# Down weights of an expert quad laid with four neighbouring rows on a partition

### Which function is being tuned?

```python
SEQ, DEPTH, D_MODEL = 256, 2, 1024
N_GROUPS, EXPERTS_PER_GROUP, TOP_K_EXPERTS = 4, 8, 2     # 32 experts
EXPERT_FF = 512
...
    def expert_block(args):
        xb, e = args
        return (jax.nn.silu(xb @ w_gate[e]) * (xb @ w_up[e])) @ w_down[e]
...
def reference(x, ...):
    for l in range(DEPTH):
        mix = hybrid_mixer(x, w_in[l], w_ret_o[l], w_dsa_o[l], w_out[l])
        h = layer_norm(DEEPNORM_ALPHA * x + mix, ln1_g[l], ln1_b[l])
        ffn = hierarchical_moe(h, ..., w_gate[l], w_up[l], w_down[l])
        x = layer_norm(DEEPNORM_ALPHA * h + ffn, ln2_g[l], ln2_b[l])
    return x
```

### What does the change do?

Row p + 128 j of a down matrix lay on partition p; now row 4 p + j does. A half, two rows of 4 KB on each partition, is one run of 8 KB in memory instead of two of 4 KB. The rows of `hidT` follow the same order, so the four transposes of `hid` read every fourth column from j on, instead of 128 neighbouring ones. The down loads are issued by the same statement as the gate and up loads. The matmuls, their operands' sizes and their order stay.

```diff
@@ -295,7 +295,7 @@
-        down_v = w_down.rearrange("l e (j p) n -> (l e) p j n", p=P)
+        down_v = w_down.rearrange("l e (p j) n -> (l e) p (j n)", p=P)
@@ -313,15 +313,9 @@
             def load(e, u, tiles, landed):
                 stage, half, n = u // (2 * QUAD), u // QUAD % 2, u % QUAD
                 v = (gate_v, up_v, down_v)[stage][bass.ds(e + n, 1)]
-                if stage < 2:
-                    sp.dma_start(tiles[u],
-                                 v[:, :, half * UNIT:(half + 1) * UNIT].rearrange("a p n -> p (a n)")
-                                 ).then_inc(landed[u], 16)
-                else:
-                    j = FC // 2
-                    sp.dma_start(tiles[u].rearrange("p (j n) -> p j n", j=j),
-                                 v[:, :, half * j:(half + 1) * j, :].rearrange("a p j n -> p (a j) n")
-                                 ).then_inc(landed[u], 16)
+                sp.dma_start(tiles[u],
+                             v[:, :, half * UNIT:(half + 1) * UNIT].rearrange("a p n -> p (a n)")
+                             ).then_inc(landed[u], 16)
@@ -593,7 +587,7 @@
                 for j in range(FC):
                     mm = nc.tensor.transpose(bank_g[:, j * P:(j + 1) * P],
-                                             hid[:, j * P:(j + 1) * P], ident)
+                                             hid[:, j:FF:FC], ident)
```

### Where does the old version spend its time?

One profiled execution on the slowest core, in us unless ns is written; L12 is line 12 of the kernel. 1 busy time (PEld: TensorE's weight loads), 2 busy tenths in 40 slices (PEclk: granted clock), 3 DMA queues, 4 the chain that ended last, 5 costly groups with the idle time before them and its releaser, 6 DMA issues. The chain is left out here.

```text
span 1872.3 us, 19677 instructions
## 1 busy us (share of the span) xinstructions
PE 1483.2 (79%) x7164; PEld 880.7 (47%) x7164; DVE 546.6 (29%) x1169; ACT 307.6 (16%) x338; POOL 0.2 (0%) x4
## 2 busy tenths in 40 slices
PE   6899999985777567756688999999767775676765
PEld 6688876434333133322377788754353332233312
DVE  3786472013111000100257864710221010001103
ACT  2235440000000000000032363300001000000000
POOL 0000000000000000000000000000000000000000
PEclk9999999995987887888879999999969888888878
DMA  5453347544899999999733444384349999999993
GB/s 195 152 180 135 135 154 273 206 156 157 361 417 417 420 418 417 417 418 420 271 114 133 159 163 152 136 302 172 135 170 420 416 416 418 421 416 417 416 420 149
DMA packets 138633, 527.19 MB, mean 282 GB/s; under 512 B 14033, under 2 KB 16081, under 8 KB 105681
## 3 DMA queue, kind: packets, MB, share of 16 engines
q1 hardware_dynamic: 136432, 519.96, 70.4%
q10 hardware_dynamic: 2144, 6.48, 1.0%
HBM read 525.36 MB, written 1.05 MB: 281 GB/s over the span
## 5 line engine op out<-in xcount | busy, mean ns | idle before, releaser
L558 PE MATMUL psum<-ring,qk 128*32 128x512 f32 x2976 | 459.8, 760 | 256.6 <-PEq L550 256.5
L558 PEld LDWEIGHTS psum<-ring,qk 128*32 128x32 f32 x2976 | 123.7, 135 | 563.1 <-issue 562.9
L429 PE MATMUL psum<-w_high,x_high 128*128 128x512 f32 (+2 forms) x672 | 270.3, 402 | 22.2 <-PEq L426 22.0
L429 PE MATMUL psum<-w_low,x_high 128*128 128x512 f32 (+2 forms) x672 | 264.0, 393 | 0.0
L429 PE MATMUL psum<-w_high,x_low 128*128 128x512 f32 (+2 forms) x672 | 263.7, 392 | 0.0
L1002 DVE TENSOR_TENSOR w_low<-ring,w_high 128x2048 fp32r<-128x2048 f32 (+2 forms) x84 | 177.1, 2150 | 43.7 <-DVEq L1001 43.7
L429 PEld LDWEIGHTS psum<-w_high,x_high 128*128 128x128 f32 x672 | 133.1, 198 | 54.7 <-issue 29.6
L748 ACT ACTIVATE w_high<-ring 128x2048 fp32r<-128x2048 f32 (+2 forms) x84 | 146.7, 1796 | 70.7 <-ACTq L746 69.2
L1161 DVE TENSOR_TENSOR qk<-psum,qk 128x512 f32<-128x512 f32 x16 | 11.1, 691 | 481.0 <-DVEq L1160 481.0
L542 PEld LDWEIGHTS psum<-aqT,h 128*128 128x128 f32 x576 | 138.6, 335 | 16.2 <-issue 16.2
L429 PEld LDWEIGHTS psum<-w_high,x_low 128*128 128x128 f32 x672 | 132.7, 197 | 27.9
(11 more groups left out here) (158 smaller groups left out, 824.6 us busy)
## 6 DMA issues: line engine op xcount, KB each, us to landing
ring<-in_w_gate_dram SPq DMA_DIRECT2D x124, 1024.0 KB, 16.0
ring<-in_w_up_dram SPq DMA_DIRECT2D x124, 1024.0 KB, 19.9
ring<-in_w_down_dram SPq DMA_DIRECT2D x124, 1024.0 KB, 18.4
ring<-in_w_in_dram SPq DMA_DIRECT2D x38, 2048.0 KB, 8.1
ring<-in_w_ret_o_dram SPq DMA_DIRECT2D x8, 2048.0 KB, 17.7
ring<-in_w_dsa_o_dram SPq DMA_DIRECT2D x4, 2048.0 KB, 8.0
ring<-in_w_out_dram SPq DMA_DIRECT2D x4, 2048.0 KB, 15.1
rg<-in_w_gate_dram SPq DMA_DIRECT2D x4, 1024.0 KB, 6.4
```

Of the source, the lines that this page charges most:

```text
L429: mm = nc.tensor.matmul(ps[:, t, 0:w], a, b[:, k, :], start=(k == 0 and m == 0), stop=(k == KC - 1 and m == 2))
L558: mm = nc.tensor.matmul(bank[s, :], lhs[:, c, s], w[:, k, n * NB:(n + 1) * NB], start=(c == 0), stop=(c == chunks - 1))
```

### What were the times without the change?

| | before |
|---|---|
| time, median of 3 runs | 1874.75 us |
| profiled execution: its time, its span | 1874.21 us, 1872.3 us |
| TensorE matmul busy | 1483.2 us (79%) |
| VectorE busy, ScalarE busy | 546.6 us (29%), 307.6 us (16%) |
| mean granted TensorE clock | 0.882 of full |
| DMA packets in all; under 8 KB | 138633; 105681 |
| DMA moved | 527.19 MB, mean 282 GB/s |
| gate, up, down loads into the ring: time from issue to landing | 16.0, 19.9, 18.4 us (medians, 1 MB each) |

### What did the forecast say?

The prediction took the expert stage as bound by its weight stream: 1874.75 us, less 7.6 us for 27 faster down halves, plus 0.8 us for strided transposes, gave 1868.0 us, range 1865.0 to 1873.0 us.

### Did it help?

New time over old: 0.9975, so close to no change.

The changed kernel takes 1870.04 us against 1874.89 us, medians of 15 executions each; the ratio is 0.9975, with a 95% interval of 0.9967 to 0.9983. The profiled execution took 1870.04 us, its span is 1868.3 us (before: 1872.3 us).

The account below looks back on a forecast made before the run.

Parts of the forecast that it names:

- The expert stage runs at the pace of its weight stream, and a down half costs 0.28 us more than a gate or up half of the same bytes: Expert stage: TensorE waits on weight loads before every gate and up half; down half 10.23 us, gate or up 9.95 us.
- The packets cost it, not the place of the down halves beside the gather and the transposes: Down loads: two 4 KB runs double the packets; rival, TensorE's gather and transposes slow them, 1875.6 us (within 0.2%: 0.17).
- 27 down halves on the path, 7.6 us: Both layers' expert stages: down halves ahead of each layer's last wait save 0.28 us each, 7.6 us in all.
- The one and a half halves of each first quad: First quad of each layer: about one and a half down halves counted among the 27, at 0.28 us each.
- The transposes of every fourth column cost 0.4 us a quad, 0.8 us on the path: Strided transposes at the gather's price: 1.0 us for four instead of 0.60, showing only in each layer's last quad.
- Nothing else moves: Rest of the kernel: the sum holds only the 7.6 us gain and 0.8 us cost, no term for other stages.

### Why was the prediction right, and where a step of it was off?

It foresaw 1868.0 us, 6.75 us less than before, within 1865.0 to 1873.0 us, and a kernel faster by over 0.2%. The measured 1870.04 us lie in the range, and the kernel is faster (ratio 0.9975, 0.9967 to 0.9983; the interval reaches a little inside 0.2%).

In what follows a half is four loads of 1 MB, half of the gate, up or down weights of one quad of experts, and the gather is the group of matmuls that fetches the next quad's tokens. The main cause of the result is that a down half comes in one run of 8 KB on each partition instead of two of 4 KB, half the packets.

- *The expert stage runs at the pace of its weight stream, and a down half costs 0.28 us more than a gate or up half of the same bytes.* Right. A quad of six halves went from 60.25 to 59.64 us, and a down half from 10.23 to 9.96 us, while a gate or up half took 9.95 and takes 9.93 us.
- *The packets cost it, not the place of the down halves beside the gather and the transposes.* Right. With the new row order and the new transposes kept, but down halves in two runs of 4 KB, a quad took 60.23 us and the kernel 1877.29 us, against 1876.72 us for the kernel before beside it. With 4 KB runs in the gate halves instead, the lower rate moved to those (10.22 us instead of 9.94 us), where no gather runs.
- *27 down halves on the path, 7.6 us.* Near in size, by two misses that cancel. From the second half of the second quad to the last up half, each layer has twelve down halves; this stretch fell from 381.54 to 377.74 us in the first layer and from 381.38 to 377.66 us in the second, 0.31 us for each down half instead of 0.28 us and 7.5 us in all. The one and a half halves of each first quad, counted at 0.84 us for both layers, didn't show: up to that second half the changed kernel was 0.18 us slower in the first layer and 0.12 us faster in the second, and in two profiles of the untouched kernel this stretch differs by 1.77 us in the second layer. That 7.5 us come so near to 7.6 us is in part luck.
- *The transposes of every fourth column cost 0.4 us a quad, 0.8 us on the path.* This term was mis-sized: it was priced as the gather, which steps eight columns. The weight load of one transpose grew from 141 to 210 ns (medians), but the four together only from 0.60 to 0.63 us, since the loads run beside the matmuls (loads from 1831.07 to 1831.75 us, matmuls from 1831.31 to 1831.95 us in the last quad). On the path that is under 0.1 us. The stages did end 0.16 and 0.18 us later behind their last wait; most of that is the last up half (6.24 us before, 6.38 us after, in the second layer), which the change doesn't touch. The Trainium skill, "SBUF — State Buffer", section "Door 1: The DMA port swizzle", says of SBUF's lines of 16 bytes that "how far you can stride for free depends on dtype: 4 fp32". Of this case the time of the group agrees, 0.63 us, and the single load, 210 ns, does not: the step of four float32 was not free, it was hidden.
- *Nothing else moves.* No term said this, but the sum took it for granted, and in the profiled pair more was lost here than the forecast missed by. The expert stages gave 7.1 us, a little more than the 6.8 us forecast; the spans differ by 4.0 us, since the first layer's mixer, which the change doesn't touch, ended 2.85 us later. It is not a cost of the change: the untouched kernel, profiled again, came 3.3 us later at the same point than in its first profile, and the changed kernel, profiled again, was there at 457.36 us, with the early kernel's 457.35 us. What differs is how long the granted clock stays at 1.2 GHz after two idle gaps of TensorE, 2.8 us and 2.2 us long, at about 65 and 83 us: by 89 us the changed kernel was 2.78 us behind. Why the clock stays down longer in one execution than in another is open. Timed again beside the kernel before, the changed one took 1868.22 us against 1876.72 us (0.9959, 0.9946 to 0.9972). The 7.1 us of the stages are a ratio of 1 - 7.1 / 1874.9 = 0.9962, inside this interval and just outside the first one. That the mixers' clock makes up the whole of the rest of the first comparison is likely by these profiles, but not shown: the other timed executions have no traces.

### What carries over to other kernels?

Where a stage runs at the pace of its DMA stream, compare the beats of loads with equal bytes: a load that lags gives an estimate of what its layout may cost, before anything is changed. Whether the layout is the cause is shown by giving the same layout to another load, as with the gate halves here. If rows can be placed so that each partition's share is one long run, and the other operand can follow by a strided read that hides behind a matmul, the stream gets the difference almost for nothing (here 0.6 us a quad for under 0.1 us on the path). Then count only the loads that TensorE waits for, and expect the untouched stages to move a single execution by as much as a gain of this size.

### What did the runs show of the hardware that was not expected?

The cost of a packet is close to a constant. A half is 4 x 128 runs of 8 KB, 32 on each of the 16 DMA engines if they share evenly. Gate halves of 8, 4 and 2 KB runs took 9.94, 10.22 and 10.84 us: 0.28 us for 32 packets more on each engine, then 0.62 us for 64 more, 8.8 and 9.7 ns a packet. This is an estimate from one trace each; the 2 KB kernel was run once. The Trainium skill, "DMA: Bandwidth & Descriptors", section "Bandwidth", puts the floor of a 4 KB transfer issued from GpSimd at 64 packets of about 10.5 ns. The cost here is of that size, but it is what one more packet adds on each engine, in loads of 1 MB issued from SyncE, and no run here shows that the two are the same cost. The rate of 4.194 MB a half falls from 422 to 410 and 387 GB/s.

The granted clock makes parts of an untouched program move from execution to execution. The first gather of the first layer began at 457.35, 457.36, 457.85, 459.92, 460.20, 460.69 and 462.99 us in seven profiles of kernels that differ ahead of it only in the layout of some of the first quad's loads, a spread of 5.6 us, more than the measured gain of this change in the first comparison. Between four of them, two of the kernel before and two of the changed one, nearly the whole difference is there by 90 us, ahead of any such load.
